# The last tile of a value stage turned and taken behind the first chunk of the stage after it

**Profile.** The page is one execution under the profiler, slowest core; times in us unless marked ns, Lnnn a source line. Parts: engine busy times, 40 slices in busy tenths (PEclk is TensorE's granted clock), DMA queues, the critical chain, the costliest instruction groups (busy, mean ns, idle before and its releaser), DMA issues.

```text
span 2272.4 us, 40774 instructions
## 1 busy us (share of the span) xinstructions
PE 2206.9 (97%) x17052; PEld 2142.5 (94%) x17052; DVE 1541.7 (68%) x2543; ACT 1168.2 (51%) x1930; POOL 20.4 (1%) x27
## 2 busy tenths in 40 slices
PE   7999999899999999999999999999999999999998
PEld 5889998899999999999999999999999999999998
DVE  6858995775568688665555765586878655567663
ACT  3635444554444567445455644444766454656443
POOL 0000000000000000000000100000000000001000
PEclk9999999999999999999999999999999999999999
DMA  9859995356655555444534555556654535354653
GB/s 368 323 175 350 368 391 197 135 191 224 191 174 168 180 184 160 150 139 149 150 111 151 164 175 162 164 172 186 195 170 149 165 121 174 121 155 154 186 177 118
DMA packets 123189, 428.18 MB, mean 188 GB/s; under 512 B 14528, under 2 KB 18816, under 8 KB 122368
## 3 DMA queue, kind: packets, MB, share of 16 engines
q1 hardware_dynamic: 123008, 425.58, 57.7%
HBM read 422.87 MB, written 2.66 MB: 187 GB/s over the span
## 4 chain that ended last, share of the span: by engine, by line
PE 86%; DVE 7%; ACT 4%; DMA 2%; issue 1%; SPq 0%; POOL 0%; DVEq 0%; ACTq 0%
PE stream L495 25%; PE stream L497 25%; PE stream L496 25%; PE stream L501 6%; DVE w_lo L396 2%; DMA raw<-in_ffn_up 2%; PE side L635 2%; PE side L642 1%; DVE mod_raw L1372 1%; ACT w_hi L888 1%; DVE mod_raw_first L1372 1%; PE side L694 1%; PE side L772 1%; ACT L1069 1%; PE side L571 0%
## 5 line engine op out<-in xcount | busy, mean ns | idle before, releaser
L495 PE MATMUL stream<-h_hi,w_hi 128*128 128x272 f32 (+1 forms) x3344 | 965.4, 289 | 8.7 <-DVE conv_out L1563 5.0
L497 PE MATMUL stream<-h_hi,w_lo 128*128 128x272 f32 (+1 forms) x3344 | 954.3, 285 | 0.0
L496 PE MATMUL stream<-h_lo,w_hi 128*128 128x272 f32 (+1 forms) x3344 | 951.9, 285 | 0.0
L396 DVE TENSOR_TENSOR w_lo<-raw,w_hi 128x1024 fp32r<-128x1024 f32 (+1 forms) x642 | 770.8, 1207 | 170.3 <-ACT w_hi L888 168.0
L888 ACT CAST w_hi<-raw 128x1024 fp32r<-128x1024 f32 (+1 forms) x642 | 655.4, 1037 | 262.9 <-DMA raw<-in_ffn_down 90.2
L495 PEld LDWEIGHTS stream<-h_hi,w_hi 128*128 128x128 f32 x3344 | 630.4, 189 | 15.6 <-issue 7.1
L497 PEld LDWEIGHTS stream<-h_hi,w_lo 128*128 128x128 f32 x3344 | 630.6, 189 | 0.0
L496 PEld LDWEIGHTS stream<-h_lo,w_hi 128*128 128x128 f32 x3344 | 629.5, 188 | 0.6
L495 PE MATMUL stream<-f_hi,w_hi 128*128 128x256 f32 (+1 forms) x704 | 199.0, 283 | 0.0
L497 PE MATMUL stream<-f_hi,w_lo 128*128 128x256 f32 (+1 forms) x704 | 198.6, 282 | 0.0
L496 PE MATMUL stream<-f_lo,w_hi 128*128 128x256 f32 (+1 forms) x704 | 198.1, 281 | 0.0
(11 more groups left out here) (320 smaller groups left out, 2843.0 us busy)
## 6 DMA issues: line engine op xcount, KB each, us to landing
raw<-in_ffn_up SPq DMA_DIRECT2D x176, 512.0 KB, 4.3
mod_raw<-in_mod_w SPq DMA_DIRECT2D x96, 512.0 KB, 5.2
raw<-in_ffn_down SPq DMA_DIRECT2D x64, 512.0 KB, 4.3
raw<-in_a_cx SPq DMA_DIRECT2D x32, 512.0 KB, 3.7
raw<-in_up_a SPq DMA_DIRECT2D x32, 512.0 KB, 3.5
raw<-in_up_b SPq DMA_DIRECT2D x32, 512.0 KB, 3.5
raw<-in_up_c SPq DMA_DIRECT2D x32, 512.0 KB, 3.5
raw<-in_b_kq SPq DMA_DIRECT2D x32, 512.0 KB, 3.5
```

Source lines behind the costliest of these rows:

```text
L396: eng.tensor_tensor(w_lo[:, x.slot, 0:x.kb * P], raw[:, x.slot, 0:x.kb * P], w_hi[:, x.slot, 0:x.kb * P].bitcast(F32), ALU.subtract).then_ ...
L495: pe.matmul(ps, w_hi[:, x.slot, W], rhs[0][:, k, off:off + n], start=first, stop=False)
L496: pe.matmul(ps, w_hi[:, x.slot, W], rhs[1][:, k, off:off + n], start=False, stop=False)
L497: return pe.matmul(ps, w_lo[:, x.slot, W], rhs[0][:, k, off:off + n], start=False, stop=last)
```

**Timings so far.**

- time, median of 3 runs: 2278.27 us (2276.96 to 2279.3)
- the profiled execution, its own time: 2274.23 us
- its span in the profile: 2272.4 us
- granted TensorE clock: 0.996
- TensorE matmuls (PE): 2206.9 us busy, 97%
- TensorE weight loads (PEld): 2142.5 us busy, 94%
- VectorE (DVE): 1541.7 us busy, 68%
- ScalarE (ACT): 1168.2 us busy, 51%
- chain that ended last: PE 86%, DVE 7%, ACT 4%, DMA 2%, issue 1%
- HBM read: 422.87 MB, 187 GB/s over the span

**Reference program.**

```python
# first block, layer 1: shared keys and values, then attention
kv = h @ w_kv                       # h: 256 x 1024, v is the half behind k: 256 x 512
q = (h1 @ w_q)                      # 8 heads of 128
p = softmax(q k^T * scale + bias)
o = p @ v

# second block, each of 2 layers: proj = rmsnorm(h) @ w_in, cut into parts
# retention: 4 heads, keys and values of 256
scores = jnp.einsum('bclhd,bcshd->bchls', qc, kc) * dmask
y = scores @ v
y = (y - mean(y)) * lax.rsqrt(var(y) + EPS)
y_c = y * jax.nn.silu(r_g)
# stick-breaking attention: 8 heads of 128
z = jnp.einsum('bthd,bshd->bhts', q_blk, kh) * scale
w = jnp.where(m, exp(log_sigmoid(z) + reverse_cumsum(l_neg) - l_neg), 0.0)
y_d = w @ v
# every branch is projected, gated and summed, then a feed-forward network follows
merged = jnp.sum(sigmoid(gate_logits) * up, axis=2)
```

**Modification.** The turn and the take of a value stage's last tile leave the end of that stage. The stage behind it (`q`, `r_g0`, `b_kq0`, `r_g1`, `b_kq1`) gets the name of the value stage as `last_turn`; TensorE turns the tile behind the first chunk of that stage, VectorE takes it after its own work for that chunk. The two waits for all copies ahead of `q` and `b_kq` become waits of the first two scores, each for the side bank that it writes.

```diff
--- before.py
+++ after.py
@@ -591,6 +591,8 @@
                 def scores(h):
                     if h >= 2:
                         pe.wait_ge(side["att_p"], h - 1)
+                    else:
+                        pe.wait_ge(sig["copied"], by["kv_v"].end["copied"] + h + 1)
                     pe.matmul(B[h % 2][:, 0:P], AQ[:, h, 0:P], AK[:, h // 2, 0:P], start=True, stop=True)
                     pe.matmul(B[h % 2][:, P:384], AQ[:, h, P:SEQ], AK[:, h // 2, :], start=True, stop=True)\
                         .then_inc(side["att_s"], 1)
@@ -621,7 +623,7 @@
                     if i >= 3:
                         values(i - 3)
 
-                run("q", split("mix1"), beside=lambda c: head(c - 1) if c else None)
+                run("q", split("mix1"), beside=lambda c: head(c - 1) if c else None, last_turn="kv_v")
 
                 run("attn_out", (side["side_lo"], 0),
                     inside={2: lambda: head(7), 3: lambda: head(8), 4: lambda: head(9), 5: lambda: head(10)})
@@ -747,18 +749,18 @@
                         sum_head(0)
                         sum_head(1)
 
-                run(f"r_g{l}", beside=beside)
+                run(f"r_g{l}", beside=beside, last_turn=f"r_v{l}")
                 run(f"up_c{l}", (side["side_lo"], 16 + 24 * l), beside=lambda t: sum_head(2 + t // 2) if t in (0, 2) else None)
 
             def stick_breaking(l):
                 p = by[f"b_kq{l}"]
-                pe.wait_ge(sig["copied"], by[f"b_v{l}"].end["copied"] + 2)
-
                 def scores(h):
                     for t in (2 * h, 2 * h + 1):
                         pe.wait_ge(bank_free[p.bank[t]], p.use[t] + 1)
                     if h >= 2:
                         pe.wait_ge(side["sb_z"], 8 * l + h - 1)
+                    else:
+                        pe.wait_ge(sig["copied"], by[f"b_v{l}"].end["copied"] + h + 1)
                     packed_scores(B[h % 2], BK, h, BQ, h).then_inc(side["sb_s"], 1)
 
                 def suffix_sums(h):
@@ -789,10 +791,10 @@
                     if i >= 2:
                         outputs(i - 2)
 
-                run(p.name, beside=lambda c: head(c // 2 - 1) if c >= 2 and c % 2 == 0 else None)
+                run(p.name, beside=lambda c: head(c // 2 - 1) if c >= 2 and c % 2 == 0 else None, last_turn=f"b_v{l}")
                 run(f"up_d{l}", (side["side_lo"], 24 + 24 * l), beside=lambda t: head(7 + t // 2) if t in (0, 2, 4) else None)
 
-            def run(name, ready=None, beside=None, inside=None):
+            def run(name, ready=None, beside=None, inside=None, last_turn=None):
                 p = by[name]
                 seen = [0, 0]
                 keep_busy(IDLE.get(name, 0))
@@ -809,13 +811,14 @@
                         group(p, xs, ready, seen, inside if i == 0 else None)
                         if first and not early:
                             sum_up(p.raw_of, p.T)
+                    if i == 0 and last_turn:
+
+                        turn(by[last_turn], by[last_turn].n - 1)
                     for x in xs:
                         if beside is not None:
                             beside(x.t)
                         if p.kind == "vtok" and x.t:
                             turn(p, x.t - 1)
-                if p.kind == "vtok":
-                    turn(p, p.n - 1)
                 if p.norm in x_no:
                     sum_up(p.norm, p.T)
 
@@ -851,7 +854,6 @@
             run("kv_k")
             pe.wait_ge(loaded["consts"], 16)
             run("kv_v")
-            pe.wait_ge(sig["copied"], by["kv_v"].end["copied"] + 2)
             pe.wait_ge(sig["gated"], by["kv_k"].end["gated"])
             attention()
             run("ffn_up1", split("ffn1"))
@@ -1421,8 +1423,6 @@
                     cut()
                     if t:
                         take_values(p, t - 1)
-                    if t == p.n - 1:
-                        take_values(p, t)
                     return
                 if p.kind == "resid":
 
@@ -1591,12 +1591,14 @@
                     stt(v, m.unsqueeze(2).to_broadcast([P, 3, 256]), -1.0 / 256, v, ALU.mult, ALU.add)\
                         .then_inc(side["v_centered"], 1)
 
-            def run(name, beside=None, ahead=None):
+            def run(name, beside=None, ahead=None, last_turn=None):
                 p = by[name]
                 for x, mods in zip(p.seq, p.mod_tiles):
                     if ahead is not None:
                         ahead(x.t)
                     tile(p, x, mods)
+                    if last_turn and x is p.seq[0]:
+                        take_values(by[last_turn], by[last_turn].n - 1)
                     if beside is not None:
                         beside(x.t)
 
@@ -1722,7 +1724,7 @@
                         dve.wait_ge(side["side_hi"], h + 1)
                         low(Hl[:, h, META:], B[3][:, 0:SEQ], Hh[:, h, META:]).then_inc(side["side_lo"], 1)
 
-                run("q", beside=lambda c: head(c - 1) if c else None)
+                run("q", beside=lambda c: head(c - 1) if c else None, last_turn="kv_v")
                 for i in range(7, 11):
                     head(i)
 
@@ -1856,7 +1858,7 @@
 
                 if l:
                     dve.memset(RG[:, :, 0:META], 0.0)
-                run(p.name, beside=beside)
+                run(p.name, beside=beside, last_turn=f"r_v{l}")
                 gate(3)
                 own.wait()
                 for h in range(4):
@@ -1892,7 +1894,7 @@
                         dve.wait_ge(side["side_hi"], 24 + 24 * l + h + 1)
                         low(Yl[:, h, :], B[3][:, 0:TOK], Yh[:, h, :]).then_inc(side["side_lo"], 1)
 
-                run(f"b_kq{l}", beside=lambda c: head(c // 2 - 1) if c >= 2 and c % 2 == 0 else None)
+                run(f"b_kq{l}", beside=lambda c: head(c // 2 - 1) if c >= 2 and c % 2 == 0 else None, last_turn=f"b_v{l}")
                 for i in range(7, 10):
                     head(i)
 
```

**Effect.** Change in run time: -0.22%.

| | before | after |
|---|---|---|
| time, median of 20 runs each | 2277.03 us (2273.73 to 2281.12) | 2271.16 us (2267.07 to 2277.01) |
| ratio of after to before, 95% interval | | 0.9978 (0.9972 to 0.9985) |
| the profiled execution, its own time | 2274.23 us | 2273.23 us |
| its span in the profile | 2272.4 us | 2271.4 us |

The ratio stands for 5.0 us less (3.4 to 6.4); the two medians lie 5.9 us apart. The single runs of one kernel lie up to 10 us apart, so the two profiled executions, 1.0 us apart in span, say little by their ends. They have to be compared seam by seam (a seam is where a value stage ends and the next stage begins): TensorE's instructions are the same and in the same order but for the moved turns, so the shift of each matmul's start from one trace to the other shows where time is won.

A forecast was written before the change was run, and what follows sets the result against it. TensorE, 97% busy, was taken to set the pace; removing five seam stops saves 2.2 + 1.7 + 2.0 = 5.9 us, about 5.4 after slower turn loads: 2278.3 - 5.4 = 2272.9 us, range 2270.8 to 2276.0.

The forecast's parts named there:

- the 0.2% that the forecast took for its bound: Whole kernel: faster by over 0.2% (below 2273.7 us) chance 0.62, within 0.2% 0.33, slower 0.05.
- 2.2 us at q: Seam from kv_v to q: weight loads stand still for 1.15 us and then 1.05 us; both stops should go.
- 1.7 us for four waits for ScalarE's copy: Once in each retention and stick-breaking layer, TensorE waits for the last tile's copy; 1.7 us together should go.
- 2.0 us for two waits for b_v: After the two b_v stages, TensorE waits for the copies of b_v; 2.0 us together should go.
- 0.1 at each seam: At each seam, a turn that follows straight on loads slower (0.31 against 0.26 us), costing some 0.1 us.
- no later wait would eat the gain: After the seams: loads and low parts run four or more chunks ahead, side chains move earlier; about 5.4 us stays.
- The way to the other side: VectorE takes tiles later; without slack to attn_out, up_c, up_d, each of five up to 3 us late, about 2288 us; slower 0.05.
- two heads: In the retention, VectorE also waits for the next stage's first chunk before it centres two heads; no separate size given.

**Why the prediction was right.**

**The cause.** The kernel became 5.0 us faster (ratio 0.9978, 0.9972 to 0.9985) because TensorE, which is 97% busy and sets the pace, no longer stops at the seams, between a value stage and the next, to wait for ScalarE's copy of the last tile and for VectorE's copy of the turned tile. In the traces TensorE's starts step forward at the five seams by 2.19, 0.37, 1.34, 0.38 and 1.35 us, 5.63 us in all, and nowhere else by anything that the change explains. The forecast was 5.4 us and 2272.9 us; measured were 5.0 (3.4 to 6.4) and 2271.16 us. Whether the gain is over the 0.2% that the forecast took for its bound is not settled: it is 0.22%, with an interval of 0.15 to 0.28%.

**The terms.** The forecast read the stops of the weight loads at the seams: 2.2 us at q, 1.7 us for four waits for ScalarE's copy, 2.0 us for two waits for b_v. It took 0.5 us off, 0.1 at each seam, since a turn that follows straight on takes longer to load than one after a stop. Some such step was needed: at a retention seam the stop was 0.44 us, the gain 0.35 to 0.38. But its size was too large: the row that it was taken from gives 0.05 us (0.31 against 0.26), and while the stops add up to 5.94 us, the steps come to 5.63. So 0.3 us were lost, 0.06 to 0.09 at each of four seams and next to nothing at q, where 2.19 of 2.20 us came through.

**The two kinds of wait are separate costs.** With the waits alone moved the steps were 2.93 us (ratio 0.9984, 0.9973 to 0.9995). With the turn alone moved, and the waits put back behind it, they were 2.90 us (ratio 0.9985, 0.9976 to 0.9994). Each alone gives about half.

**Nothing takes it back.** The forecast held that no later wait would eat the gain. Between the seams the two traces keep their distance to within 0.2 us, but for 1.5 us lost near 1745 us and 1.5 us won again near 1859 us, where the TensorE clock was lowered in one execution and not in the other. From 300 us on every other stop of the weight loads over 0.3 us stands in both traces with the same size to within 0.05 us, and no new one has come. At a larger dose the same holds: with every value tile turned right behind its own chunk TensorE's stops for the tiles grew by 28.1 us and the kernel by 28.9 us (25.7 to 32.1).

**The way to the other side was not taken.** The fear was that VectorE, which works in order, would take the tile too late for the side work that the stages attn_out, up_c and up_d wait for. That work has slack: with turn and take behind the second chunk in place of the first the steps were the same to 0.01 us and the ratio 0.9976 (0.9965 to 0.9988). The forecast spoke of two heads that VectorE centres behind the take of the retention; it is one. In the trace the centring behind the late take ends at 999.49 us, and VectorE goes straight on with the mask of the retention scores; TensorE does not wait for it.

**What the forecast left out.** It put the median of before at 2278.3 us from three runs; of 20 runs it was 2277.0. The predicted time came out 1.7 us high, 1.2 of them for that reason. The rest lies within the interval of the gain.

**What the profiled executions would have said.** Their spans differ by 1.0 us only, since the one after was 4.88 us late before it reached the first changed instruction: it waited 3.1 us where the other waited 0.2 in the stretch from 250 to 300 us, and its clock was low for longer near 160 us (6.8 us against 3.4). Between 250 and 300 us, 1.7 us of the wait are ScalarE's late copy of a tile: it stands in ScalarE's order behind a cast that waited 3.96 us for its weights and began 4.9 us later than the same cast before. Why the weights landed later in that execution stays open, and so does the cause of VectorE's 1.4 us.

**What to carry to other kernels.**

Where a matmul engine works through stages and a tile of one stage passes through two other engines before the next step on it, put that step behind the first piece of the next stage's work, and let only its true reader wait. What it gives is read from the idle time in front of the weight loads at the seam, in this kernel about 0.4 us for one copy (1.15 us at kv_v, where VectorE scales the tile before ScalarE copies it) and 1.0 us for the way through VectorE and back. The rows of the matmuls, whose ends are modelled, show less: 0.70 against 0.99 us at b_kq0, nothing against 0.44 at r_g0 (timeline of PE, before, the turns of r_v0's last two tiles and then b_kq0's first matmul):

```profile
990.43 1.19 PE L571 MATMUL side<-consts,conv_out 128*128 128x128 f32 x6
...
1110.36 0.39 PE L495 MATMUL stream<-h_hi,w_hi 128*128 128x272 f32 x1 [0.70 <-DVE b_v L1584]
```

For a gain of a quarter of a per cent compare the shift of matching instructions, not the spans of two single executions.

**What the runs showed of the hardware.**

Between the first 30 us and the last 7 us of an execution the granted TensorE clock fell to its lower level (1.2 of 2.4 GHz) for stretches of 3.4 us, in one case 6.8 us, two or three times, and not at the same places each time. The windows (stretch, us, busy us of PE, PEld, DVE, ACT and POOL with instructions, granted clock, DMA share, GB/s) of the kernel before and then of the kernel after:

```profile
155.00:170.00 15.00, 11.90 (x80) 11.34 (x79) 8.87 (x17) 5.94 (x12) 0.00 (x0) 0.89 0.16 59
1740.00:1755.00 15.00, 12.18 (x104) 12.01 (x104) 10.45 (x14) 10.17 (x14) 0.00 (x0) 1.00 0.41 137
1855.00:1865.00 10.00, 7.78 (x54) 7.60 (x53) 5.74 (x7) 7.63 (x11) 0.00 (x0) 0.83 0.32 104
```

```profile
155.00:170.00 15.00, 11.57 (x68) 10.98 (x67) 8.30 (x16) 5.46 (x11) 0.00 (x0) 0.77 0.19 63
1740.00:1755.00 15.00, 12.19 (x91) 12.01 (x90) 9.17 (x13) 9.72 (x15) 0.00 (x0) 0.89 0.34 102
1855.00:1865.00 10.00, 7.82 (x66) 7.64 (x65) 6.74 (x9) 8.79 (x14) 0.00 (x0) 1.00 0.36 115
```

In 15 us at 0.89 about 15 x 0.11 = 1.7 us of full clock are missing, at 0.77 about 3.4 us. In the six traces there are 15 such falls, and each began within 1.5 us of the end of a stop of TensorE of 2.2 to 4.5 us (timeline of PE, before, near 160 and near 1859 us):

```profile
159.71 0.48 PE L495 MATMUL stream<-ra_hi,w_hi 128*128 128x258 f32 x1 [3.10 <-DVE x_res L1433]
...
1858.77 0.36 PE L495 MATMUL stream<-y_hi,w_hi 128*128 128x256 f32 x1 [2.22 <-ACT conv_in L991]
```

Not every stop of that size was followed by one, only 15 of 24: the stop near 1859 us was followed by a fall in the execution before and by none in the one after, and the one near 1745 us the other way round. At each of these two places the execution with the fall lost 1.5 us against the other, by the starts of TensorE. The stops at the five seams, 0.4 to 1.2 us each, were followed by none, nor was any other stop of up to 2.0 us. So a longer stop can go with a loss beyond itself in one execution and without it in the next. Single runs of the changed kernel had mean granted clocks of 0.994 to 0.998, so this is likely a part of their spread; how large a part is not shown. The Trainium skill, page "TensorE: Matmul & The Clock Gate", section "Part 1: The HAM clock gate", says that the gate lets through half or all of the clock's pulses depending on how busy the engine has lately been; the two levels and the stops ahead of each fall agree with that here.
